# Split mixer projections, first routed head moved ahead, and fourteen row buffers for an expert gather

### Which function is being tuned?

```python
def first_block(x, c, ...):                 # 256 tokens, D = 1024
    ...                                     # y: attention and pooling branches, 512 wide each
    y_attn = dsa_attention(...) @ w_up_attn
    y_pool = pool_mixer(...) @ w_up_pool
    g_attn, g_pool = split(sigmoid(zg), 2)
    x = x + gate1 * ((g_attn * y_attn + g_pool * y_pool) @ w_out)
    h2 = rms_norm(x, g_norm2) * (1 + scale2) + shift2
    return x + gate2 * peer_ffn(h2, ...)

def peer_ffn(h, w_q, sub_keys, u, v):       # per block of 128 tokens
    q = (h @ w_q).reshape(128, 8, 2, 64)    # 8 heads
    s = einsum('nhpd,hpkd->nhpk', q, sub_keys)
    top_s, top_i = top_k(s, 16)             # then the 16 best of 16 x 16 sums
    ...
    expert = i1 * 128 + i2                  # 8 x 16 experts of each token
    act = gelu(einsum('nd,ned->ne', h, u[expert]))
    return einsum('ne,ned->nd', gate * act, v[expert])

def second_block(h, ...):                   # 4 SwiGLU FFNs of width 2816, an S5 mixer, a MoBA mixer
```

### Which lines change?

It has four parts. The operands of up and wo are split into fp32r halves, hi by ScalarE and lo by GpSimd or VectorE, and each float32 matmul becomes three fp32r matmuls; the loads of wo come in another order. The query projections and key scores go by token tile: all eight heads of t = 0, then the transposes of t = 1, then all eight heads of t = 1. VectorE routes head 0 before it normalizes and copies tile 1, and s5_coefs moves to just before head 1. The gather has fourteen row buffers, one more in hT and one more in ring slot 0. In the FFNs the copy gu_hi waits for gu_done in place of a_done, and in FFN 0 the table work of S5 comes before the split of the next unit.

```diff
-UVB = 12
+UVB = 14
...
+              + [hT[:, :, :].rearrange("p a b -> p (a b)").rearrange("p (a b) -> p a b", b=D),
+                 ring[:, 0, 0:2 * D].rearrange("p (a b) -> p a b", b=D)])
...  # TensorE: up
-                    for b, src in enumerate((yat, ypT)):
+                    for b, src in ((1, yp_hi), (0, ya_hi)):
...
+                            for m, (w, y) in enumerate(((hi, src[:, k, :]), (hi, y_lo[:, b, k, :]), (lo, src[:, k, :]))):
+                                mm = pe.matmul(PB[c][:, b * T:(b + 1) * T], lhsT=w, rhs=y,
+                                               start=(k == 0 and m == 0), stop=(k == 3 and m == 2))
...  # TensorE: wo
+                        for m, (x, w) in enumerate(((mix_hi, wo_hi[i]), (mix_hi, wo_lo(i)), (mix_lo, wo_hi[i]))):
...  # TensorE: pq
-            early_head()
-            h2_transposes(1)
...
+            for t in range(TT):
+                if t:
+                    h2_transposes(1)
+                pe.wait_ge(h1_act, t + 1)
+                pe.wait_ge(h1_dve, t + 1)
+                for h in range(PH):
+                    m = PH * t + h
+                    project(m)
+                    if m == 0:
                         key_scores(0)
...
+                    elif h > 1 or t:
+                        key_scores(m - 1)
+            key_scores(NUNIT - 1)
...  # VectorE
             for dc in range(DC):
...
+                tell(v.tensor_tensor(tmp[:, c, T:2 * T], tmp[:, 0, 0:T], tmp[:, 1, 0:T], ALU.add), mix_sum)
+                if dc:
+                    mix_low(dc - 1)
                 s5_grids(dc)
...
+                if dc in (3, 4):
+                    scale_wo(dc - 3)
+            mix_low(DC - 1)
+            split_wo(2)
+            split_wo(3)
...
             wo_residual(1)
-            wo_root(1, (sq_act, 2), var_ready, (root_ready, 2), rstd_ready)
-            h2_row(1)
-            keep_h2(1)
...
-            for k in range(LEAD):
-                for step in range(4):
-                    route(k, step)
+            for step in range(4):
+                route(0, step)
+            wo_root(1, (sq_act, 2), var_ready, (root_ready, 2), rstd_ready)
+            h2_row(1)
+            keep_h2(1)
+            s5_coefs()
+            for step in range(4):
+                route(1, step)
...
+                    if f == 0:
+                        s5_tables(j)
                     if j + 2 < FU:
                         split_gate_up(j + 2)
-                    if f == 0:
-                        s5_tables(j)
...  # ScalarE, FFN
-                    act.wait_ge(a_done, i * NS + (a0 + j + 1))
+                    if a0 + j > 1:
+                        act.wait_ge(gu_done, i * NS + (a0 + j - 1))
...  # GpSimd
+            split_up(2)
+            split_up(3)
+            for i in (2, 3):
...
+                tell(g.tensor_tensor(wv, wv, brow[:, 0, :].unsqueeze(1).broadcast_to([P, 2, D]), ALU.mult), w_lo_pool)
+            for i in (0, 1):
+                pool.wait_ge(w_hi, 4 + i + 1)
+                tell(g.tensor_tensor(wo_lo(i), ring[:, UNIT[("wo", i)] % NS, 0:2 * D], wo_hi[i][:, :].bitcast(F32),
+                                     ALU.subtract), w_lo_pool)
...  # GpSimd: the buffers of the gather
                     elif n == 7:
                         pool.wait_ge(unit_done, UNIT[("pq", 2)] + 1)
                     elif n == 10:
-                        pool.wait_ge(sc_full, PH)
+                        pool.wait_ge(sc_full, NUNIT)
+                    elif n == 12:
+                        pool.wait_ge(unit_done, UNIT[("pq", 3)] + 1)
```

More of the change, by code:

```diff
@@ L94 @@
 UNIT = {(name, i): u for u, (name, i, _) in enumerate(PLAN)}
-TWO_CHUNKS = ("tz", "zg", "up", "pq", "s5in", "glu")
+TWO_CHUNKS = ("tz", "zg", "up", "s5in", "glu")
 HALVES = {}
@@ L136, in sem @@
             return ctx.enter_context(nc.semaphore(name))
+        ring_at = -(-nc.sbuf_base // 32) * 32
         ring = sb("ring", [P, NS, SLOT])
         X = sb("X", [P, TT, D])
+        XN_at = nc.sbuf_base
         XN = sb("XN", [P, TT, D])
@@ L191, in build @@
         sq = part(5632, TT, 12, HD)
-        vn = part(7168, TT, HD)
+        vn = part(28488, TT, HD)
         iw = part(7296, TT, IH)
@@ L206, in build, with up_lo, wo_lo @@
         PT = part(23880, 3, 2, 4 * P)
-        yat = part(22856, 4, T)
-        ypT = part(11528, 4, T)
-        mixT = part(24904, DC, T)
+        ya_hi = split_at("ya_hi", [P, 4, T], arena_at + 4 * 22856)
+        yp_hi = split_at("yp_hi", [P, 4, T], arena_at + 4 * 11528)
+        y_lo = split_at("y_lo", [P, 2, 4, T], arena_at + 4 * 18760)
+        mix_hi = split_at("mix_hi", [P, DC, T], arena_at + 4 * 24904)
+        mix_lo = split_at("mix_lo", [P, DC, T], arena_at + 4 * 20808)
+        ring_r = split_at("ring_r", [P, NS, SLOT], ring_at)
+        up_hi = [split_at(f"up_hi{i}", [P, 2 * D], at) for i, at in
+                 enumerate((arena_at + 4 * 4096, arena_at + 4 * 12616, XN_at, arena_at + 4 * 8192))]
+        wo_hi = [split_at(f"wo_hi{i}", [P, 2 * D], arena_at + 4 * at) for i, at in
+                 enumerate((6144, 12616, 8192, 16712))]
+        def up_lo(i, c):
+            if i < 2:
+                return ring_r[:, UNIT[("up", i)] % NS, c * D:(c + 1) * D]
+            return ring_r[:, 2 * (i - 2) + c, 2 * D:3 * D]
+        def wo_lo(i):
+            return ring_r[:, UNIT[("wo", i)] % NS, 0:2 * D]
         tmp = part(26952, 2, 512)
@@ L252, in build @@
               + [ring_tail[:, 2048 * j:2048 * (j + 1)].rearrange("p (a b) -> p a b", b=D) for j in range(3)]
-              + [part(4096 + 2048 * j, 2, D) for j in range(2)])
+              + [part(4096 + 2048 * j, 2, D) for j in range(2)]
+              + [hT[:, :, :].rearrange("p a b -> p (a b)").rearrange("p (a b) -> p a b", b=D),
+                 ring[:, 0, 0:2 * D].rearrange("p (a b) -> p a b", b=D)])
         Ec = part(0, NPAIR, HALF)
@@ L309, in diag @@
             j = n % UVB
+            if j >= 12:
+                return dg[:, j - 12, :]
             return diag_lo[:, j, :] if j < 8 else diag_hi[:, j - 8, :]
@@ L341, in build @@
         sq_act, dg_ready, h2_ready = sem("sq_act"), sem("dg_ready"), sem("h2_ready")
-        t0_full, wo_scaled = sem("t0_full"), sem("wo_scaled")
+        t0_full = sem("t0_full")
+        w_hi, w_lo_dve, w_lo_pool = sem("w_hi"), sem("w_lo_dve"), sem("w_lo_pool")
         sq0_act, var0_ready, root0_ready = sem("sq0_act"), sem("var0_ready"), sem("root0_ready")
         h1_act, h1_dve = sem("h1_act"), sem("h1_dve")
-        q0_full, q0_done, sc0_full, sc0_done = sem("q0_full"), sem("q0_done"), sem("sc0_full"), sem("sc0_done")
+        pq_full = sem("pq_full")
         tr_full, hT_dve, hT_act = sem("tr_full"), sem("hT_dve"), sem("hT_act")
@@ L354, in build @@
         pt_full, pt_act, pt_dve = sem("pt_full"), sem("pt_act"), sem("pt_dve")
-        av_full, av_done = sem("av_full"), sem("av_done")
-        mixp_ready, pg_full, pg_act, pg_dve = sem("mixp_ready"), sem("pg_full"), sem("pg_act"), sem("pg_dve")
-        mixT_done = sem("mixT_done")
+        av_full = sem("av_full")
+        mixp_ready, pg_full, y_hi_done, y_lo_done = sem("mixp_ready"), sem("pg_full"), sem("y_hi_done"), sem("y_lo_done")
+        mix_sum, mix_hi_done, mixT_done = sem("mix_sum"), sem("mix_hi_done"), sem("mixT_done")
         x_done = sem("x_done")
@@ L477, in _ @@
             load("up", 4)
-            load("wo", 4)
+            for i in (2, 0, 3, 1):
+                u = UNIT[("wo", i)]
+                if i < 2:
+                    sp.wait_ge(unit_done, u - NS + 1)
+                else:
+                    sp.wait_ge(w_lo_pool, i)
+                sp.dma_start(ring[:, u % NS, 0:PLAN[u][2]], a["wo"][i]).then_inc(w_here[u % NS], 16)
+            sp.dma_start(skd[:, :, :], a["skd"]).then_inc(sk_here, 16)
             load("pq", 4)
@@ L745, in _ @@
             pe.wait_ge(small_here, 48)
+            pe.wait_ge(tz_done, 22)
+            for g in range(4):
+                pe.matmul(PB[g // 2][:, (g % 2) * T:(g % 2 + 1) * T], lhsT=wgrp[:, g, :], rhs=pw0[:, g, 0:T],
+                          start=True, stop=True).then_inc(pg_full, 1)
             pe.wait_ge(pt_act, 3)
             pe.wait_ge(pt_dve, 3)
-            for g in range(4):
-                pe.matmul(PB[2 + g][:, 0:T], lhsT=wgrp[:, g, :], rhs=pw0[:, g, 0:T],
-                          start=True, stop=True).then_inc(pg_full, 1)
             for t in range(TT):
@@ L756, in _ @@
                 mm.then_inc(av_full, 1)
[L758 to L761, removed]
             for i in range(4):
-                u = UNIT[("up", i)]
-                here(u)
+                if i in (0, 2, 3):
+                    pe.wait_ge(w_lo_pool, max(i, 1))
+                else:
+                    pe.wait_ge(w_lo_dve, 1)
                 for c in range(2):
@@ L767, in _ @@
                     if dc >= 2:
-                        pe.wait_ge(mixT_done, dc - 1)
-                    for b, src in enumerate((yat, ypT)):
```

(215 more changed lines are left out.)

15 lines of the change are left out of this document (1 added, 14 removed).

### What did one profiled run look like?

The page is one execution under the profiler, slowest core; times in us unless marked ns, Lnnn a source line. Parts: engine busy times, 40 slices in busy tenths (PEclk is TensorE's granted clock), DMA queues, the critical chain, the costliest instruction groups (busy, mean ns, idle before and its releaser), DMA issues.

```text
span 1988.4 us, 24322 instructions
## 1 busy us (share of the span) xinstructions
PE 1786.9 (90%) x9244; PEld 1335.5 (67%) x9244; DVE 1435.9 (72%) x2699; ACT 583.0 (29%) x754; POOL 403.7 (20%) x368
## 2 busy tenths in 40 slices
PE   6999888777777877789999898999999999989999
PEld 4787553333333333338889777899989997779998
DVE  7887588888888888767777697565566555867555
ACT  1232110011001100005444310354554544456442
POOL 0010144444544445420000188000000000000000
PEclk8999999889988899999999999999999999999999
DMA  9853499999999999984444421535554554534553
GB/s 394 336 187 106 150 419 421 421 422 421 422 421 421 419 418 419 406 343 191 174 185 169 148 86 64 198 141 190 190 191 159 190 190 141 185 112 160 186 190 116
DMA packets 63851, 502.09 MB, mean 253 GB/s; under 512 B 7200, under 2 KB 7456, under 8 KB 11296
## 3 DMA queue, kind: packets, MB, share of 16 engines
q0 software_dynamic: 37008, 268.98, 32.7%
q1 hardware_dynamic: 25776, 229.40, 31.4%
q10 hardware_dynamic: 992, 2.74, 0.3%
HBM read 500.04 MB, written 1.05 MB: 252 GB/s over the span
## 4 chain that ended last, share of the span: by engine, by line
PE 58%; DVE 17%; DMA 16%; issue 4%; ACT 3%; POOL 1%; SPq 0%; DVEq 0%; ACTq 0%; POOLq 0%
PE PB L874 20%; DMA arena<-in_uv,eidx 11%; PE PB L885 9%; PE PB L856 8%; DMA ring<-in_uv,eidx 4%; PE PB L675 3%; DVE arena L1580 3%; PE PB L557 2%; PE PB L1014 2%; PE PB L604 2%; ACT gu_hi L2208 1%; PE PB L839 1%; PE PB L792 1%; PE PB L661 1%; PE PB L771 1%
## 5 line engine op out<-in xcount | busy, mean ns | idle before, releaser
L856 PE MATMUL PB<-arena 128*128 128x512 f32 x604 | 312.4, 676 | 94.2 <-DVE arena L1591 94.2
L874 PE MATMUL PB<-h_hi,gu_hi 128*128 128x256 f32 x1344 | 378.0, 281 | 5.0 <-DVE gu_lo L1631 4.9
L874 PE MATMUL PB<-h_hi,gu_lo 128*128 128x256 f32 x1344 | 377.0, 280 | 0.0
L874 PE MATMUL PB<-h_lo,gu_hi 128*128 128x256 f32 x1344 | 375.8, 280 | 0.0
L856 PEld LDWEIGHTS PB<-arena 128*128 128x128 f32 x604 | 127.1, 216 | 279.0 <-issue 151.9
L1631 DVE TENSOR_TENSOR gu_lo<-ring,gu_hi 128x2048 fp32r<-128x2048 f32 x85 | 194.9, 2293 | 158.4 <-ACT gu_hi L2208 158.1
L2404 POOL DMA_INDIRECT arena<-in_uv,eidx x193 | 220.0, 1140 | 338.0 <-PE PB L856 220.5
L1580 DVE CUSTOM_DVE_ANT_0 arena<-arena,XN 128x1024 f32<-128x1024 f32 x187 | 223.2, 1222 | 67.6 <-DMA arena<-in_uv,eidx 67.3
L874 PEld LDWEIGHTS PB<-h_hi,gu_hi 128*128 128x128 f32 x1344 | 254.1, 189 | 12.7 <-DVE gu_lo L1631 10.0
L874 PEld LDWEIGHTS PB<-h_lo,gu_hi 128*128 128x128 f32 x1344 | 252.0, 188 | 2.7
L874 PEld LDWEIGHTS PB<-h_hi,gu_lo 128*128 128x128 f32 x1344 | 252.7, 188 | 0.0
(11 more groups left out here) (407 smaller groups left out, 2920.6 us busy)
## 6 DMA issues: line engine op xcount, KB each, us to landing
ring<-in_ffn SPq DMA_DIRECT2D x88, 1536.0 KB, 6.4
arena<-in_ada SPq DMA_DIRECT2D x24, 768.0 KB, 9.2
ring<-in_qkv SPq DMA_DIRECT2D x12, 1024.0 KB, 4.8
ring<-in_zg SPq DMA_DIRECT2D x8, 1024.0 KB, 5.2
ring<-in_s5b SPq DMA_DIRECT2D x8, 1024.0 KB, 4.8
ring<-in_ada SPq DMA_DIRECT2D x4, 1536.0 KB, 13.7
ring<-in_up SPq DMA_DIRECT2D x4, 1024.0 KB, 4.8
ring<-in_wo SPq DMA_DIRECT2D x4, 1024.0 KB, 4.9
```

The costliest lines, as they stand in the source:

```text
L856: mm = pe.matmul(PB[2 + 2 * t + h][:, :], lhsT=diag(n), rhs=uv[n % UVB][:, 1, h * 512:(h + 1) * 512], start=False, stop=False, skip_group_ ...
L874: mm = pe.matmul(PB[j % 2][:, b * T:(b + 1) * T], lhsT=w[:, j % 2, o:o + P], rhs=h[:, k, :], start=(k == 0 and m == 0), stop=(k == DC - 1 ...
```

### How long did it take before?

| what | before |
|---|---|
| median of 3 runs | 1990.49 us (1988.64 to 1990.56) |
| profiled execution | 1990.15 us, span 1988.4 us |
| busy share: TensorE, VectorE, ScalarE, GpSimd | 90%, 72%, 29%, 20% |
| mean granted TensorE clock | 0.963 |
| gather queue | 268.98 MB, 32.7% of 16 engines' span |
| weights queue | 229.40 MB, 31.4% |

### What was predicted before the run?

From the first gathered row on, the prediction took the DMA engines to bound the kernel. It summed -7 (split) + 2 (order and stream) - 1 (FFN edits) = -6 us, to about 1985 us, between 1975 and 1994.

### What happened to the run time?

The edit hardly moved the run time (+0.2%).

The kernel takes 1993.21 us after the change (median of 20 runs, 1990.12 to 1995.58) against 1990.34 us before: ratio 1.002, 95% interval 1.0013 to 1.0026. It is slower by a little, where 1985 us was forecast. The profiled execution took 1991.71 us.

The account below looks back on a forecast made before the run.

Parts of the forecast that it names:

- TensorE sets the pace there, but the splits load the other engines and lengthen the chains behind each chunk; I count 7 of the 10 us: In up and wo: three fp32r products save 5 us on each; 7 us counted after the load on other engines.
- The counter-case that the prediction named: Splits on GpSimd and VectorE come late for wo, eating its gain; pause grows to 15 us; 1996 us; slower had 0.17.
- head order and stream: Routing and gather: head 0 routed 5 us earlier, then the stream idles some 7 us; about 2 us net cost.
- more buffers were worth nothing: In the gather: DMA engines bound it, 269 MB of rows take about 637 us, and more buffers cannot shorten them.
- perhaps 1 us, as TensorE waits little there: In the FFNs: the FFN edits give perhaps 1 us, because TensorE waits little there.

### Why was the prediction wrong?

**The main cause.** The kernel became 2.9 us slower because GpSimd's part of the split held up VectorE. Between 160 and 201 us GpSimd runs six tensor_tensor operations of 2.4 to 4.8 us that read SBUF; six VectorE operations that meet them take 23.9 us in place of 4.9. With those GpSimd operations cut to 8 columns the kernel took 1970.56 us, 22.7 us less than the changed kernel and 20 us less than the one before. The Trainium skill, "SBUF — State Buffer", section "Who interferes with whom", says that VectorE and GpSimd share a port pair as an exclusive lock, taken by a VectorE operation with two SBUF inputs when GpSimd reads SBUF, and by a tensor_scalar in a two-port mode. The trace agrees: a tensor_tensor of 0.69 us took 4.95 us and a tensor_scalar of 0.43 us took 4.62 us, each until GpSimd's operation had ended; the trace does not name the mode of the tensor_scalar. It also shows which operations are left alone: VectorE's products of one input in PSUM and one in SBUF kept their 0.42 us in the middle of a GpSimd operation (at 196.1 and 196.6 us), and the sum of two SBUF inputs right behind them took 3.77 us. Whether a GpSimd operation of the same length that does not read SBUF would leave VectorE alone was not tried.

**The step that failed: "TensorE sets the pace there, but the splits load the other engines and lengthen the chains behind each chunk; I count 7 of the 10 us".** The saving on TensorE was sized fairly: an fp32r record of 256 columns follows the last after 0.12 us, as forecast. But the forecast took only 3 of the 10 us off for the load on the other engines, and nothing in it lets a GpSimd operation lengthen a VectorE operation beside it. VectorE was at 22.9 of 32.4 us busy from 160 to 192.4 us already and carried the gated sums that release TensorE; after the change it was busy for 45.1 of 48.2 us (stretch, then busy TensorE, weight loads, VectorE, ScalarE, GpSimd, then clock, DMA share, GB/s; before, then after):

```profile
160.00:192.40 32.40, 29.79 (x136) 24.87 (x133) 22.93 (x46) 2.12 (x3) 0.00 (x0) 1.00 0.32 107
...
160.00:208.20 48.20, 30.97 (x194) 28.87 (x193) 45.13 (x53) 11.02 (x13) 23.58 (x6) 0.82 0.27 102
```

After the change the chain that ended last runs through VectorE's operations from 160.3 to 203.6 us with no gap above 0.02 us: VectorE set the pace, not TensorE. Held up, it made the up-projections wait 14.2 us for it (2.2 us with GpSimd quiet), and the first query projection started 7.2 us later in place of 7 us earlier: a term of -7 was +7 at that point. The counter-case that the prediction named, splits that "come late for wo", had the right engines and the wrong mechanism: TensorE never waited for a result of GpSimd's split.

**A small second factor: the clock.** With TensorE standing still for up to 5.8 us at a time, the granted clock fell in the same stretch, to 0.82 of full from 160 to 208 us, where it had been 1.00 before the change. After a wait of 5.4 us that ended at 171.3 us the records of up follow each other after 0.21 us until 174.4 us and then after 0.12 us again: the 1.2 GHz level and the 2.4 GHz level. Little of this lay on the path: VectorE waited for a matmul of up only once, for 1.8 us at 160 us, before the clock fell. In wo, 60 records from 208.2 us on took 15.7 us at a clock of 0.89, and 14.1 us at 1.00 with GpSimd's operations cut; so the clock cost some 1.5 us of the delay.

**Right: head order and stream.** The early routing was forecast to bring the first row 5 us forward and the pause to give back 7 us, a net cost of 2 us. Alone, the order and buffers fetched the first row 5.4 us earlier, then the eighth row waited 17.1 us for the projections (4.5 us before) while the seven fetched rows drained, and the last row landed 1.7 us later: 1990.37 us, ratio 1.0001. The gather is bound by its DMA engines at some 421 GB/s, so an early start is worth only what is not lost in a pause afterwards. With twelve buffers in place of fourteen the changed kernel took 1992.76 us: more buffers were worth nothing, as forecast.

**Mis-sized: the FFN edits, "perhaps 1 us, as TensorE waits little there".** With them alone (ScalarE's copy gu_hi released earlier, the table work ahead of the next split) the kernel took 1983.41 us, 7 us less. In FFN 0 TensorE's listed waits for the low half of the weights came to 4.9 us, in ten pieces of at most 0.5 us, and to 0.5 us with the edits; FFN 0 became 6.9 us shorter. A unit with a table step took VectorE 9.2 us (act_gs from 929.0 to 938.2 us), because ScalarE's copy of 1.9 us waited for the end of VectorE's unit and VectorE then waited for the copy; with the edits the loop is open and a unit takes TensorE 8.4 us. A sign stood on the page of the kernel before, summed over the four FFNs: VectorE waiting 158 us for ScalarE's copy and ScalarE 152 us for VectorE, each for the other:

```profile
L1631 DVE TENSOR_TENSOR gu_lo<-ring,gu_hi 128x2048 fp32r<-128x2048 f32 x85 | 194.9, 2293 | 158.4 <-ACT gu_hi L2208 158.1
...
L2208 ACT CAST gu_hi<-ring 128x2048 fp32r<-128x2048 f32 x84 | 160.4, 1910 | 152.0 <-DVE a_lo L1653 151.8
```

The sign alone does not tell the gain: 118.6 of the 158 us lay in the other three FFNs, whose units have no table step, and from the first row that the S5 mixer writes to the end the kernel took 697.3 us before and 697.2 us with the edits.

**The sum.** If the parts add up, FFN edits of -7 us and order and buffers of 0 leave some +10 us to the split, as the whole is +2.9 us; the traces, whose last row landed 5.8 us later than with order and buffers alone, give less, and the split was not run alone. With GpSimd's operations cut the whole is -20 us and the split some -13 us. That kernel leaves GpSimd's low halves and its scaling of two units of wo out of the computation, so its time is what the split would give if they cost nothing elsewhere; a kernel that makes them elsewhere was not tried.

### What carries over to other kernels?

Before work is handed to GpSimd, look at what VectorE does in the same stretch: where both read SBUF, the handed-over operation can cost VectorE nearly its whole duration. ScalarE, VectorE itself, or a stretch where VectorE idles are the places to try instead; none was tried here. Where two engines wait for each other in turn, by nearly the same time, they form a loop, and its length is to be compared with the pace of the engine that seems to bound the stage: here the loop of 9.2 us against 8.4 us cost 7 us in one FFN, and the same waits cost nothing in three others. An early start of a stream that is bound by bandwidth is worth only as much as its buffers can carry without a pause.

### What did the runs show of the hardware?

A GpSimd tensor_tensor of 2048 float32 columns took 4.7 to 4.8 us, where VectorE did the same subtraction in 2.29 us. So moving an operation of this kind from VectorE to GpSimd freed 2.29 us there and could block it for up to 4.3 us. Single profiles differ by up to 4 us in the S5 stage, which no kernel here changes: from the first row of X that FFN 0 writes to the first that the S5 mixer writes it took 186.5 us in the profile of before, 187.5 us after, 184.4 us with the FFN edits alone and 183.6 us with twelve buffers; differences of that size between single profiles are not read as effects.
